# The input stage of a transformer block: replicated norm weights, another order of normalisation, transposes inside the K units, part of the copies on ScalarE, and 69 pre-converted weight slices instead of 71

## What was changed

The norm weights are loaded already replicated, 128x2048 float32 (1 MB), on the queue of the input tiles behind the first tile; the four one-row matmuls and two copies go. In each K round VectorE normalises the next tile first, then writes the K result, then copies `hT` out; before it was copy, K result, normalise. For tiles 0 to 3 ScalarE copies the second half of the transposed tile, each time after the statistics of the tile two further on, and the first K unit waits for all four of these copies. The transposes of a tile now stand between matmuls 8 and 9 of a K unit instead of after the unit. Slice 5 of experts 12 and 14 is no longer converted ahead: 69 slices instead of 71, and the units of weights 2 and 3 carry 2 and 4 conversions instead of 3 and 5.

```diff
-CONV = [... (1, 3, 5) if ex == 31 or (ex >= 12 and ex % 2 == 0) else (1, 3)]
+CONV = [... (1, 3, 5) if ex == 31 or (ex >= 16 and ex % 2 == 0) else (1, 3)]
...
-            2: [(s_qk, 11), (s_qk, 13), (s_qk, 15)],
-            3: [(s_qk, v) for v in (18, 21, 24, 27, 30)],
+            2: [(s_qk, 10), (s_qk, 14)],
+            3: [(s_qk, v) for v in (18, 21, 25, 29)],
...
+        def hTd_count(i, half):
+            return i + 1 if i < 4 else 2 * i - 3 + half
...  sync_program
-                    e.dma_start(out=g1r, in_=g1_d).then_inc(s_g1, 16)
+                    e.dma_start(out=g1B, in_=g1B_d).then_inc(s_g1, 16)
...  tensor_program, tr_x
-                    if i:
-                        e.wait_ge(s_hTd, 2 * i - 1 + half)
+                    if i and half and i <= 4:
+                        e.wait_ge(s_hTa, i)
+                    elif i:
+                        e.wait_ge(s_hTd, hTd_count(i - 1, half))
...
-            e.wait_ge(s_g1, 16)
-            for n in range(4):
-                t = e.matmul(ps[:, n, :], ones_f[0:1, :], g1r[:, n * 512:(n + 1) * 512], start=True, stop=True)
-            t.then_inc(s_g1p, 1)
...
                 if n < 16 and hh == 0:
-                    e.wait_ge(s_hTd, 8 * tg + 8)
+                    e.wait_ge(s_hTd, hTd_count(4 * tg + 3, 0 if tg == 0 else 1))
+                    if tg == 0:
+                        e.wait_ge(s_hTa, 4)
...
                 for k in range(16):
                     t = e.matmul(ps[:, n % 4, :], w4[:, hh, k, :], hTs(k, tg * 512, 512), ...)
+                    if k == 7 and n < 12:
+                        tr_x(4 + n)
                 t.then_inc(s_qk, 1)
                 if n:
                     sumsq(n - 1)
-                if n < 12:
-                    tr_x(4 + n)
...  scalar_program
+            def hT_act(i):
+                e.wait_ge(s_tp1, 2 * i + 2)
+                e.activation(out=hTall(i)[:, 8:16, :], in_=ps[:, 7, :]..., func=AF.Copy).then_inc(s_hTa, 1)
...
-            e.wait_ge(s_g1p, 1)
-            for n in range(2):
-                e.activation(out=g1B[:, n * 1024:(n + 1) * 1024], in_=psf(2 * n, 2), func=AF.Copy).then_inc(s_g1c, 1)
             stats(0)
             stats(1)
             for i in range(4):
                 stats(i + 2)
+                hT_act(i)
...  vector_program
             def hT_dve(i):
-                for half in range(2):
+                for half in range(1 if i < 4 else 2):
...
             for m in range(32):
+                if m < 11:
+                    xnorm(m + 5)
+                if m:
+                    K_out(m - 1)
                 if m < 12:
                     hT_dve(m + 4)
-                if m:
-                    K_out(m - 1)
-                if m < 11:
-                    xnorm(m + 5)
```

More of the change, by code:

```diff
@@ L17 @@
 NEXP = 32
-CONV = [(ex, j) for ex in range(2, 32) for j in ((1, 3, 5) if ex == 31 or (ex >= 12 and ex % 2 == 0) else (1, 3))]
+CONV = [(ex, j) for ex in range(2, 32) for j in ((1, 3, 5) if ex == 31 or (ex >= 16 and ex % 2 == 0) else (1, 3))]
 def build():
@@ L30, in build @@
     par_d = din("par", [128, 2])
-    g1_d = din("g1", [1, 2048])
+    g1B_d = din("g1B", [128, 2048])
     g2B_d = din("g2B", [128, 2048])
@@ L115, in build @@
         g1B = cv(TR + 8 * KB, 8 * KB)
-        g1r = cv(A1, 8 * KB)[0:1, :]
         xs = [cv(A3 + i * 8 * KB, 8 * KB) for i in range(3)] + [cv(A2 + (16 + i * 8) * KB, 8 * KB) for i in range(2)]
@@ L214, in acc_view @@
             return ps[:, b:b + 2, 0:258].rearrange("p a (b n) -> p a b n", b=2)
-        s_g1p = sem("g1_spread_mm")
-        s_g1c = sem("g1_spread_copy")
         s_iota = sem("iota")
@@ L231, in build @@
         s_rt1 = sem("p1_ln")
+        s_hTa = sem("hT_act")
         s_rc1 = sem("p1_rstd")
@@ L865, in scalar_program @@
             e.wait_ge(s_cdve, 1)
+            def hT_act(i):
+                e.wait_ge(s_tp1, 2 * i + 2)
+                e.activation(out=hTall(i)[:, 8:16, :], in_=ps[:, 7, :].bitcast(BF16).rearrange("p (k n) -> p k n", n=128), func=AF.Copy).then_inc(s_hTa, 1)
             def stats(i):
@@ L1021, in vector_program @@
             e.tensor_scalar(triS_bf, iota_f, pidx, None, ALU.is_gt).then_inc(s_cdve, 1)
-            e.wait_ge(s_g1c, 2)
+            e.wait_ge(s_g1, 16)
             def xnorm(i):
@@ L1374, in prep_inputs @@
     shared = {
-        "g1": f(norm1_g[0]).reshape(1, 2048),
+        "g1B": rep(norm1_g[0]),
         "g2B": rep(norm2_g[0]),
```

## The program it belongs to

```python
h = rms_norm(x, norm1_g)                     # x: 4 x 2048 x 2048
z = h @ w_in                                 # u, v, q, k, va, f, gates
y_sgu = chunked_sgu(gelu(u), gelu(v), ...) @ w_proj_sgu
y_fox = forgetting_attention(q, k, va, f) @ w_proj_fox     # q, k RMS-normed per head
x = x + (g_sgu * y_sgu + g_fox * y_fox) @ w_out
h2 = rms_norm(x, norm2_g)
x = x + hierarchical_moe(h2, ...)            # 32 experts, top 2
```

## Baseline

| what | us |
|---|---|
| median time | 2137.52 |
| span of the profiled execution, slowest core | 2126.6 |
| spans of the eight cores | 2110.5 to 2126.6 |
| PE / DVE / ACT / POOL busy | 1900.0 / 886.5 / 458.9 / 260.4 |
| 8 KB row of norm weights in flight, on the chain of waits | 1.49 to 7.57 |
| four one-row matmuls that spread it (L482), on the chain | 7.71 to 14.89 |
| PE idle at L801 (expert matmuls) until a `wx` transfer landed, whole run | 108.7 |
| PE idle at L470 (transposes) until L1028 (normalise) | 11.6 |
| PE idle at L470 and at L498 (K matmuls) until L1033 (copy out) | 4.5 and 5.8 |

### Its profile

How to read it: one execution, slowest core, us unless ns; L and a number is a source line. 1 busy time by engine, 2 the same in 40 slices (tenths; PEclk the granted TensorE clock), 3 DMA queues, 4 the chain that set the end, 5 groups by cost and what they waited for, 6 DMA issues and landing times.

```text
span 2126.6 us, 33194 instructions; the slowest of 8 cores (2110.5 to 2126.6 us)
## 1 busy us (share of the span) xinstructions
PE 1900.0 (89%) x13100; PEld 1044.2 (49%) x13100; DVE 886.5 (42%) x1364; ACT 458.9 (22%) x713; POOL 260.4 (12%) x496
## 2 busy tenths in 40 slices
PE   5899899899889999999996888898888889898986
PEld 3444454565334444444574545554555555554552
DVE  4711021121271220222254455555555655565655
ACT  5642004793241101110131101110110011110110
POOL 0000001000011111001111121111111111111110
PEclk9999899999999999999998899999999999999998
DMA  9999989999999999999999999999999999999996
GB/s 259 198 129 126 122 99 119 134 119 118 155 109 154 136 135 139 137 172 211 131 125 147 197 203 209 199 198 210 213 214 211 211 211 215 210 211 218 219 212 216
DMA packets 70231, 369.60 MB, mean 174 GB/s; under 512 B 9441, under 2 KB 9569, under 8 KB 54497
## 3 DMA queue, kind: packets, MB, share of 16 engines
q0 software_dynamic: 63600, 330.37, 94.4%
q1 hardware_dynamic: 6482, 37.12, 5.2%
HBM read 614.94 MB, written 82.84 MB: 328 GB/s over the span
## 4 chain that ended last, share of the span: by engine, by line
PE 50%; DMA 39%; issue 4%; DVE 4%; ACT 1%; POOL 1%; DVEq 0%; ACTq 0%; POOLq 0%; SPq 0%
DMA arena<-wx 35%; PE ps L671 10%; PE ps L517 5%; PE ps L701 5%; PE ps L686 5%; PE ps L801 4%; PE ps L498 3%; PE ps L552 3%; PE ps L846 2%; PE ps L587 2%; DMA arena<-wd 2%; PE ps L569 2%; PE ps L782 1%; PE ps L615 1%; PE ps L723 1%
## 5 line engine op out<-in xcount | busy, mean ns | idle before, releaser
L1285 DVE TENSOR_TENSOR arena<-arena,ps 128x1024 f32<-128x1024 f32 x256 | 312.0, 1221 | 198.6 <-PE ps L846 196.9
L801 PE MATMUL ps<-arena 128*128 128x512 bf16 x1024 | 279.6, 400 | 111.0 <-DMA arena<-wx 108.7
L846 PE MATMUL ps<-arena 128*128 128x512 bf16 x1024 | 277.7, 396 | 4.0 <-DVE arena L1285 2.5
L782 PE MATMUL ps<-arena 128*128 128x128 bf16 x4096 | 240.5, 220 | 4.2 <-DVE arena L1267 3.3
L782 PEld LDWEIGHTS ps<-arena 128*128 128x128 bf16 x4096 | 232.8, 98 | 4.4 <-issue 4.4
L801 PEld LDWEIGHTS ps<-arena 128*128 128x128 bf16 x1024 | 99.6, 101 | 258.8 <-issue 163.3
L671 PE MATMUL ps<-arena 128*128 128x512 bf16 x1024 | 223.2, 380 | 0.5 <-ACT arena L947 0.3
L431 POOL DMA_DIRECT2D arena<-wx x242 | 128.8, 542 | 690.5 <-PE ps L833 371.4
L846 PEld LDWEIGHTS ps<-arena 128*128 128x128 bf16 x1024 | 102.9, 101 | 139.7 <-issue 31.2
L671 PEld LDWEIGHTS ps<-arena 128*128 128x128 bf16 x1024 | 100.3, 98 | 122.3 <-issue 2.8
L1281 DVE CAST arena<-ps 128x1024 bf16<-128x1024 f32 x64 | 78.4, 1225 | 156.2 <-PE ps L782 156.2
(11 more groups left out here) (182 smaller groups left out, 1889.7 us busy)
## 6 DMA issues: line engine op xcount, KB each, us to landing
arena<-wx POOLq DMA_DIRECT2D x242, 512.0 KB, 21.4
wb<-wx POOLq DMA_DIRECT2D x71, 1024.0 KB, 34.1
arena<-wb POOLq DMA_DIRECT2D x71, 1024.0 KB, 25.5
arena<-wd POOLq DMA_DIRECT2D x104, 512.0 KB, 21.3
arena<-xo SPq DMA_DIRECT2D x16, 1024.0 KB, 16.1
arena<-xp SPq DMA_DIRECT2D x8, 1024.0 KB, 13.3
out<-arena SPq DMA_DIRECT2D x8, 1024.0 KB, 6.0
arena<-g2B SPq DMA_DIRECT2D x1, 1024.0 KB, 34.7
```

Source lines behind the costliest of these rows:

```text
L782: t = e.matmul(psG[:, cc * 128:(cc + 1) * 128], h2[:, j, c_ * 128:(c_ + 1) * 128], Sm[:, j, :], start=(j == 0), stop=(j == 7))
L801: t = e.matmul(ps[:, bank, :], XeT[ex % 2][:, c_, :], w3[:, k, :], start=(c_ == 0), stop=(c_ == 15))
L846: t = e.matmul(ps[:, 2 * hf + nn, :], SgT[x % 8][:, j, :], Yb[x % 4][:, n * 512:(n + 1) * 512], start=(q == 0), stop=(q == 1))
L1285: e.tensor_tensor(out=x1[:, j, hf * 1024:(hf + 1) * 1024], in0=x1[:, j, hf * 1024:(hf + 1) * 1024], in1=psf(2 * hf, 2), op=ALU.add).then_i ...
```

## A guess before measuring

Input stage bound by TensorE with gaps, expert stage by weight transfers: 6 us gained in K units, 1 lost at the start, 5.5 lost in experts, sum about 0, leaning slightly to a gain: 2135.5 us, range 2128.5 to 2141.5.

## Measured

New time over old: 1.0113, so slower.

The changed kernel takes 2161.14 us (median of four, 2158.61 to 2162.95), the kernel before in the same job 2137.52 us (2137.3 to 2139.63): ratio 1.0113, 95% interval 1.0098 to 1.0127. The change costs 23.6 us. The profiled execution of the changed kernel has a span of 2158.4 us on its slowest core; that of the kernel before was 2126.6 us, about 10 us under its own timed median, so the two traces stand 31.8 us apart, and stretches have to be compared, not spans.

What follows compares the result with a forecast made beforehand.

Steps and rivals of the forecast that it cites:

- 0.19 for slower: Whole kernel: the predicted chance of being slower by over 0.2%, beside 0.38 for faster and 0.43 for within 0.2%.
- Normalising first and transposing in the middle of a unit should close most of the gaps, 6 us gained: Twelve K units with transposes: about 8 us are gaps and a slow first unit; the new order saves an estimated 6 us.
- the net gain that the prediction had added up: Input stage: 6 us from closed gaps less 1 us lost at the start, net 5 us gained.
- The first K matmul starts about 1 us later, or even earlier: Start of the K units: first unit at about 37 to 38 us instead of 36.22, 1 us lost, or possibly before 36.
- the terms named: Start: tile 5's data at 34.78 us, then 1.9 us for squares, 0.7 for the root, 1.0 for a copy.
- The lean to an earlier start: Start: tile 5, requested about 9 us earlier, may start the K units before 36 us; hence a slight lean to a gain.
- a way to a slower time, 2143 us: Input stage: extra megabyte delays tile 5 and later tiles some 4 us each, gaps stay, only the two slices show; 2143 us.
- Two slices that are no longer converted cost 5.5 us in the expert stage: Expert stage: a converted slice is worth 2.8 us; experts 12 and 14 lose theirs, 5.5 us lost.

## Afterwards

### Why the prediction was wrong

The prediction was 2135.5 us, range 2128.5 to 2141.5, with 0.19 for slower; measured were 2161.14. It was a sum of three terms: the K units, their start, and the expert stage.

**Normalising first and transposing in the middle of a unit should close most of the gaps, 6 us gained.** This is the step that failed. The twelve K units with transposes took 87.2 us instead of 66.6 on the slowest cores of the two traces, and 86.2 instead of 69.1 in the median of the eight cores: 17 to 21 us lost, and this is the main cause of the slower time. The prediction looked at the wait that the new order removes (transposes for the normalisation) and not at what the other two operations had changed places for: the copy that frees the transposes' PSUM bank now stands behind the K result, which needs a matmul issued at a unit's end, while the transposes that need the copy stand in the middle of the next unit. A round then runs in series through sum of squares, logarithm, exponential, K result, copy, transposes and half a unit, 6.31 us, and ahead of the units 4, 8 and 12, the first on four new tiles, TensorE waits 3.9 us each time. On the slowest cores 15 us of the loss are idle time of TensorE (23.0 instead of 8.0) and 5.7 us are longer busy time at a lower granted clock (0.94 on average, once 0.50). The proof is a swap of two operations: with only VectorE's copy moved before the K result, the twelve units took 59.9 us and the kernel 2136.3 us, 24.8 us less than the change as it was; kernels that kept the order took 2155.7 to 2164.8 us in the same job. With the transposes put back behind the unit instead, it took 2145 us, and the twelve units as long as before the change (68.9 and 69.1 us in the median). Neither part costs much alone.

With the copy before the K result the gaps do close, and by more than the 6 us of the prediction: the twelve units take 60.3 us in the median, 8.8 less than before. That this kernel's 2136.3 us lies within 1 us of the predicted 2135.5 is in part luck. Its first K matmul comes 3.8 us later than before (39.3 against 35.5 in the median), not 1, and the two deviations cancel: its K stage ends 5.0 us earlier (175.8 against 180.8), the net gain that the prediction had added up.

**The first K matmul starts about 1 us later, or even earlier.** Too small: it started 4.0 us later (40.25 against 36.22), 3.4 in the median. The mechanism named was the right one. The timeline of the changed kernel has it in three rows:

```profile
36.22 1.91 ACT L875 ACTIVATE arena<-arena 128x2048 bf16<-128x2048 f32 x1 [2.22 <-DMA arena<-xp]
...
39.08 1.02 ACT L871 ACTIVATE arena<-ps 128x1024 bf16<-128x1024 bf16 x1 [0.18 <-issue]
...
40.25 3.57 PE L500 MATMUL ps<-arena 128*128 128x512 bf16 x8 [5.09 <-ACT arena L871]
```

ScalarE's fourth copy stands behind the squares of tile 5, and these wait for its transfer. Of the 3.0 us that it missed by, 1.2 are in the sum itself: the terms named, data at 34.78 us and then 1.9, 0.7 and 1.0 us, give 38.4 us and not 37 to 38, so 2.2 us lost and not 1. Another 1.4 us are the tile, which landed that much later than before (1.9 us in the median) although it was requested earlier, at the end of the first normalisation (14.7 us instead of 21.9). That fits a queue that was nearly full (DMA share 0.92) with 1 MB more in it, but no run took the megabyte away. The last 0.4 us are small gaps. The lean to an earlier start was unfounded. The 4 us aren't worth 4 us either: with ScalarE's copy put ahead of the squares the first matmul came at 35.56 us and the kernel took 2164.5 us, no less, since the third unit still had to wait for a later tile.

The prediction named a way to a slower time, 2143 us: the extra megabyte delays tile 5 and those behind it by some 4 us each and the gaps stay. The delay was there at about half that size (1.9 us for tile 5 and 1.8 for tile 7, medians), but it is not the cause: the kernel with only VectorE's copy moved carries the same megabyte and took 2136.3 us.

**Two slices that are no longer converted cost 5.5 us in the expert stage.** Right in sign and size: with 71 slices the changed kernel took 2156.3 us instead of 2161.1, 4.8 us less, and its expert stage took 950.4 us instead of 956.6 in the median of the eight cores, against 956.5 to 958.4 in the three other kernels with 69 slices. The interval of the timed ratio is too wide to show it; it is the expert stage, core by core, that does.

### What to carry to other kernels

When operations change places on an engine that works in order, write down for each of them what it waits for and who waits for it, the ones that moved back as well as the one that moved forward; then look for a ring that leads through another engine's program and measure its length against the round. Two harmless moves can close one together. And a gain at the start counts only as far as the next wait that is set by something else, here a tile's transfer at 48 us.

### What the runs showed of the hardware

A wait can cost more than its length: with the transposes put back behind the unit, TensorE waited 3.48 us once, and the 16 matmuls that followed took 5.30 us instead of 3.62, at a granted clock of 0.67 on average, so 5.2 us were lost in all. The granted clock column doesn't show every slow start: the first 8 K matmuls of the changed kernel took 3.57 us, against 1.89 in later rounds, in a stretch for which the column has 1.00. The kernel before shows the same: its first 16 took 5.86 us instead of 3.62.

```profile
40.25:43.60 3.35, 3.35 (x8) 1.14 (x9) 1.18 (x1) 1.28 (x1) 0.00 (x0) 1.00 1.03 267
```
